# A hybrid state-space and attention layer on eight cores: one block of engine lists for both stages, and projection 12 moved behind the first outputs

## The chip, the cores and the metric

The kernel runs on all 8 NeuronCores of one Trainium2 chip. Cores 0 to 3 are on one die, 4 to 7 on the other. A time is device microseconds of the slowest core. Each core has five instruction lists that run side by side and meet through semaphores: TensorE (PE: matmuls; PEld: its weight loads), VectorE (DVE), ScalarE (ACT), GpSimd (POOL) and SyncE (SP), which issues all DMAs. An engine works through its own list in order: an instruction that waits holds up all that stands behind it.

## The reference

One layer over 4096 positions of width 1024, in float32. x is normalised and multiplied with one weight matrix, and the product is split into u, g_ssm, q, k, v and g_attn:

```python
z = _rmsnorm(h, norm_g[l]) @ w_in[l]
u, g_ssm, q, k, v, g_attn = jnp.split(z, SPLITS, axis=-1)
y_ssm = _s5_branch(u, ...) * jax.nn.silu(g_ssm)
y_attn = _swa_branch(q, k, v, attn_sinks[l], rel_bias) * jax.nn.silu(g_attn)
h = h + jnp.concatenate([y_ssm, y_attn], axis=-1) @ w_out[l]
return _rmsnorm(h, final_norm_g)
```

The S5 branch drives 32 groups of 16 channels, each into a complex diagonal state of 64, by a linear recurrence over all positions; then y = Re(C s) + D u, GELU and a sigmoid gate (a matmul with glu_w). The other branch is attention of 8 query heads on 2 key heads, in chunks of 64 queries that see their own chunk and the one before, with a bias by distance and a sink per head.

## The kernel before

Each core owns 512 positions and computes everything for them. It needs the state that the recurrence has reached before its first position, so the work has two stages, each with a block of engine lists of its own; at the end of a block all engines meet in a barrier.

**The past (method past, L267 on).** 14 blocks of 256 positions ahead of the core's own are multiplied with the u columns of w_in (piece 0, in two float16 parts, so three matmuls per product). The result u is weighted with powers of the state matrix and summed to one state per group. The last part runs 16 late pairs of groups (pair, L885; pair_state, L678), four sums of which count q_ready up to 4. Between the pairs TensorE projects u of the own positions (L945, four column blocks o; ScalarE moves them, L509, and counts u_moved up to TILES + 4), and SP stores them (u_t). In the same stretch pieces 1 and 2 of w_in (the q columns) are split into their float16 parts.

**The own positions (method own_tokens, L1016 on).** w_in comes in pieces; of each, ScalarE squares it (square_piece), TensorE spreads the sum (spread_energy), VectorE makes a scale of it (scale_piece, L221 to L238), ScalarE writes the high half row by row (piece_hi, L250) and VectorE the low half (piece_lo, L258; row k needs the high half of row k, and the high half of row k the low half of row k - 2). project(n) (L1230) multiplies: n = 0 to 3 are q, 4 to 6 k, v and the halo, 7 to 10 g_ssm, 11 to 14 g_attn; 11 and 12 use piece 6, 13 and 14 piece 7. project(n) writes acc half n % 2, and ScalarE's move(n) empties it. One projection is 24 matmuls of 512 columns.

At the start of this stage GpSimd makes a 4608-wide product (c_im, L1895), then the powers of the drive (L1878 to L1899), a memset (L1900) and an angle table (L1901). VectorE negates the sinks (minus_sink, a 128x8 operation recorded at L1609), multiplies output_powers (L1608, 4608 wide), prepares piece 3 and 4, adds the powers (L1626), prepares piece 5, and moves the taps (L1641) that TensorE makes (L1251) after project(8).

Then the recurrence over the own positions, in four quarters q of 8 groups. For each: drive_quarter(q) (L1274, 16 matmuls of 64 columns into d_ps half q % 2), ScalarE's move_drive(q), turn(2q) (L1285, a 512-column float32 matmul), VectorE's scan_quarter (L1659 to L1672; counts spread), turn(2q + 1), VectorE's finish_state (L1678; counts state_ready), outputs(q) (L1297, L1298, 64-column float32 matmuls) and ScalarE's move_y(q); SP stores y and loads it back in another layout for GELU. turn(2q + 1) waits for scan q, scan q for turn(2q), and outputs(q) for finish_state.

Attention: scores(n) (L1313), VectorE's soften(n) (L1687 to L1695), ScalarE's exponent(n) (L1490, L1492), GpSimd's norm, turn_weights, values. ScalarE's list has move(13) ahead of exponent(0), and GELU (L1551) behind exponent(3). After it come the gate unit (L1356), the output projection (project_out, L1366) and the final norm.

What sets the order is the text of the five lists. TensorE's, before, from project(9) on: project(9), drive_quarter(0), project(10), drive_quarter(1), turn(0), project(11), drive_quarter(2), project(12), turn(1), turn(2), outputs(0), drive_quarter(3), turn(3), turn(4), outputs(1), turn(5), turn(6), outputs(2), scores(0), project(13), turn(7), scores(1), outputs(3), scores(2), and so on.

## Time and profile before

| | |
|---|---|
| median of the runs | 497.66 us (497.65 to 497.67, 2 runs) |
| the profiled execution | 497.81 us, span of its slowest core (3) 495.8 us |
| spans of cores 0 to 7 | 485.2, 490.1, 483.2, 495.8, 493.9, 493.8, 495.4, 491.8 |
| mean granted clock of cores 0 to 7 | 0.956, 0.936, 0.959, 0.929, 0.937, 0.937, 0.939, 0.936 |
| busy on core 3 | PE 421.5 (85%), DVE 366.4 (74%), ACT 253.9 (51%), POOL 172.5 (35%) |
| chain that ended last, by engine | PE 22%, DVE 16%, issue 5%, ACT 5% |

The profile is one execution; times inside it are microseconds from the start of a core's span. The span is the time from the first to the last instruction of a core; what the execution took beyond it (about 2 us) lies around it. A line of the timeline gives start, length, engine, source line, operation, output and input tiles, the number of merged instructions, and in brackets the idle time before and what ended it. The granted clock is a share of TensorE's full clock: 1.00 is 2.4 GHz, 0.50 is 1.2 GHz. Tiles that share memory with an earlier tile may carry the earlier one's name (past_gate_attn is gate_attn).

### The profile page before, as it was taken

How to read it: one execution, taken by the hardware profiler on the slowest of the kernel's cores; microseconds unless marked ns; L12 is line 12 of the kernel's file. 1: busy time of each engine (PE TensorE's matmuls, PEld its weight loads, DVE VectorE, ACT ScalarE, POOL GpSimd, SP SyncE). 2: the span in 40 equal slices, each digit the busy share in tenths (PEclk: the TensorE clock that was granted, in tenths of full speed). 3: DMA queues.
4: the chain of work that ended last, by engine and by line, in shares of the span. 5: the costliest groups of instructions: out<-in, count | busy, mean ns of one | idle time of the engine just before them, and what ended most of it. 6: DMA issues, size and time to landing. Idle time of an engine off the chain costs nothing. (4 is left out here: it accounts for less than half of the span.)

```text
span 495.8 us, 5948 instructions; the slowest of 8 cores (483.2 to 495.8 us)
## 1 busy us (share of the span) xinstructions
PE 421.5 (85%) x2115; PEld 232.3 (47%) x2115; DVE 366.4 (74%) x594; ACT 253.9 (51%) x413; POOL 172.5 (35%) x173
## 2 busy tenths in 40 slices
PE   0298899988899999988849998899897996498994
PEld 0143344433455555554514474655585674144441
DVE  0466658989886879597999898895946699849552
ACT  2776579887744432422404556528124487837221
POOL 0001304731164263276859999280000033300000
PEclk9998999999899999988959999999765799699999
DMA  7988797654456222200089136232312316300051
GB/s 214 339 296 288 184 348 260 233 177 172 163 198 220 91 86 85 85 23 21 21 226 138 13 53 203 26 71 86 127 23 43 64 23 254 107 1 1 0 180 75
DMA packets 25333, 64.64 MB, mean 130 GB/s; under 512 B 14280, under 2 KB 16136, under 8 KB 19528
## 3 DMA queue, kind: packets, MB, share of 16 engines
q1 hardware_dynamic: 25304, 64.26, 42.5%
q8 instruction: 17, 0.28, 0.2%
q14 instruction: 12, 0.10, 0.1%
HBM read 58.20 MB, written 4.61 MB: 127 GB/s over the span
## 5 line engine op out<-in xcount | busy, mean ns | idle before, releaser
L881 PE MATMUL past_acc<-all_weights 128*128 128x512 f16 x448 | 138.1, 394 | 10.4 <-ACT past_u L449 5.9
L881 PE MATMUL past_acc<-all_weights,past_ring_lo 128*128 128x512 f16 x224 | 85.5, 387 | 0.0
L1230 PE MATMUL own_acc<-all_weights 128*128 128x512 f16 x312 | 72.3, 391 | 7.2 <-PEq L270 7.2
L881 PEld LDWEIGHTS past_acc<-all_weights 128*128 128x128 f16 x448 | 45.0, 103 | 65.1 <-issue 13.8
L250 ACT ACTIVATE all_weights<-all_weights,all_gain_scaled 128x256 f16<-128x256 f32 (+1 forms) x64 | 31.9, 529 | 54.7 <-DVE all_weights L258 28.3
L258 DVE SCALAR_TENSOR_TENSOR all_weights<-all_weights,all_gain_scaled 128x256 f16<-128x256 f32 (+1 forms) x64 | 52.4, 866 | 6.9 <-ACT all_weights L250 6.7
L1230 PEld LDWEIGHTS own_acc<-all_weights 128*128 128x128 f16 x312 | 31.0, 101 | 45.1 <-issue 12.4
L424 ACT ACTIVATE past_tok<-past_tok 128x1024 f32<-128x1024 f32 x32 | 33.4, 1045 | 10.9 <-DMA past_tok<-in_x_tok 10.9
L881 PEld LDWEIGHTS past_acc<-all_weights,past_ring_lo 128*128 128x128 f16 x224 | 22.2, 99 | 27.6 <-issue 2.1
L1891 POOL TENSOR_TENSOR own_toeplitz<-own_toeplitz,own_m 128x1024 f32<-128x1024 f32 x4 | 8.0, 2008 | 76.2 <-DVE own_m L1700 76.2
L449 ACT ACTIVATE past_u<-past_acc,past_unscale 128x512 f32<-128x512 f32 x26 | 17.6, 678 | 31.0 <-PE past_acc L881 30.9
L891 PE MATMUL past_v_ps<-past_u,past_powers 128*128 128x224 f32 x128 | 29.3, 364 | 4.0 <-DVE past_tok L690 4.0
L690 DVE TENSOR_TENSOR past_spun<-past_v_ps,past_e_cs 128x448 f32<-128x448 f32 x42 | 24.0, 616 | 11.3 <-PE past_v_ps L891 11.2
L823 POOL TENSOR_TENSOR past_spun<-past_spun 128x448 f32<-128x448 f32 (+2 forms) x24 | 21.4, 892 | 27.0 <-DVE past_spun L690 25.7
L823 POOL TENSOR_TENSOR past_tok<-past_tok 128x448 f32<-128x448 f32 (+2 forms) x33 | 25.2, 765 | 13.9 <-DVE past_tok L690 12.1
L781 POOL TENSOR_TENSOR past_energy<-past_token_ms 128x1 f32<-128x1 f32 x11 | 4.9, 448 | 67.0 <-ACT past_tok L424 67.0
L891 PEld LDWEIGHTS past_v_ps<-past_u,past_powers 128*128 128x128 f32 x128 | 24.0, 192 | 7.8 <-DVE past_tok L690 5.4
L553 DVE SCALAR_TENSOR_TENSOR past_ring_lo<-past_raw_two,past_guard,all_weights 128x2048 f16<-128x2048 f32 x9 | 21.9, 2436 | 5.3 <-ACT all_weights L434 5.2
L945 PE MATMUL past_acc<-all_weights 128*128 128x512 f16 x96 | 24.6, 414 | 0.0
L1366 PE MATMUL own_d_ps<-all_weights,own_toeplitz 128*128 128x512 f16 x96 | 22.2, 379 | 2.3 <-DVE all_weights L1011 2.3
L206 ACT ACTIVATE all_weights<-all_weights 128x1024 bf16<-128x1024 f32 (+1 forms) x16 | 18.6, 1160 | 7.7 <-DMA all_weights<-in_w 7.1
L1915 POOL TENSOR_TENSOR own_stat<-own_stat,all_cst 128x1 f32<-128x1 f32 x4 | 2.2, 553 | 57.6 <-DVE own_stat L1861 57.6
(280 smaller groups left out, 828.0 us busy)
## 6 DMA issues: line engine op xcount, KB each, us to landing
past_tok<-in_x_tok SPq DMA_DIRECT2D x16, 1024.0 KB, 8.7
past_raw_two<-in_x_t SPq DMA_DIRECT2D x11, 1024.0 KB, 6.6
all_weights<-in_w SPq DMA_DIRECT2D x9, 1024.0 KB, 6.2
all_weights<-in_x_t SPq DMA_DIRECT2D x5, 1024.0 KB, 7.7
past_u<-rows SPq DMA_DIRECT2D x4, 768.0 KB, 8.8
all_weights<-in_w_out SPq DMA_DIRECT2D x1, 2560.0 KB, 9.0
own_cos<-in_x_own SPq DMA_DIRECT2D x4, 512.0 KB, 7.4
out<-own_sin SPq DMA_DIRECT2D x8, 256.0 KB, 2.1
```

The costliest lines, as they stand in the source:

```text
L206: self.nc.scalar.activation(unused, raw[:, half * KT // 2:(half + 1) * KT // 2, :].rearrange("p k m -> p (k m)"), ACT.Square, accum_out=se ...
L250: self.nc.scalar.activation(hi[:, k, :], raw[:, k, :], ACT.Identity, scale=self.gain_scaled[:, p, k:k + 1]).then_inc(self.w_hi_done, 1)
L258: self.nc.vector.scalar_tensor_tensor(out=lo[:, k, :], in0=raw[:, k, :], scalar=self.gain_scaled[:, p, k:k + 1], in1=hi[:, k, :], op0=MUL, ...
L424: last = nc.scalar.activation(tok[:, b % 2, n], tok[:, b % 2, n], ACT.Square, accum_out=token_ms[:, b, n:n + 1])
L553: nc.vector.scalar_tensor_tensor(out=x_lo(b), in0=raw[b % 3], scalar=guard[:, b, 0:1], in1=x_hi(b), op0=MUL, op1=SUB).then_inc(lo_ready, 1)
L690: last = nc.vector.tensor_tensor(spun[:, x * 2 * HALF * GROUP:(x + 1) * 2 * HALF * GROUP].rearrange("p (g b h) -> p g b h", g=2, b=HALF), ...
L823: adding.link(nc.gpsimd.tensor_tensor(x[:, :, 0:half], x[:, :, 0:half], x[:, :, left - half:left], ADD))
L881: last = nc.tensor.matmul(acc[:, t % 2, :], x[:, b % 2, k, at], w[:, k, :], start=m == 0, stop=m == len(steps) - 1)
L891: last = nc.tensor.matmul(v_ps[:, n % 2, e * HALF * GROUP:(e + 1) * HALF * GROUP], powers[:, gr].rearrange("p v n -> p (v n)"), u[:, half ...
L945: last = nc.tensor.matmul(acc[:, o % 2, :], w[:, k, o * P:(o + 1) * P], x[:, k, :], start=m == 0, stop=m == len(steps) - 1)
L1230: last = nc.tensor.matmul(out, w[:, k, c0:c0 + P], x[:, k, :], start=m == 0, stop=m == last_step)
L1366: last = nc.tensor.matmul(out_ps[t % 2][:, half, :], c[:, k, t * P:(t + 1) * P], w[:, k, half * 512:half * 512 + 512], start=k == 0 and n ...
```

## The change

Two things at once.

A single block: both stages add their lists to one block, opened in build, so no barrier stands between them. Semaphores now live to the end of the kernel. What the barrier did is done by waits: SP's and GpSimd's second lists begin with a wait for q_ready 4; TensorE's project(0) and project(1) wait for the third and fourth move of own u, and the table matmul (the first use of other PSUM) for all pairs to be used and for the scale of piece 2. VectorE's first list ended with a wait for q_ready 4 already, and ScalarE's second list began with a wait for the stored u.

The order of the scans: in TensorE's list drive_quarter(2) and project(12) go behind outputs(0), drive_quarter(3) behind outputs(1), turn(7) and outputs(3) ahead of scores(0) and project(13). ScalarE's moves follow; rows 2 to 7 of piece 7's high half go behind move_y(3). In VectorE's list finish_state(1) and the second scan go ahead of measure_gate, the third scan ahead of the glu weights' rows, the fourth scan and finish_state(7) ahead of piece 7's rows, and minus_sink goes from the start of the stage to just ahead of soften(0).

```diff
     def build(self):
-        with ExitStack() as ctx:
+        with ExitStack() as ctx, ExitStack() as self.sems, self.nc.Block() as self.block:
...
+            self.u_moved, self.v_used, self.q_ready = u_moved, v_used, q_ready
...
-            block = ctx.enter_context(nc.Block())
+            block = self.block
...
             @block.sync
             def _(sp):
+                sp.wait_ge(self.q_ready, 4)
...
+                pe.wait_ge(self.u_moved, TILES + 3)
                 project(0)
+                pe.wait_ge(self.u_moved, TILES + 4)
                 project(1)
+                pe.wait_ge(self.v_used, GROUPS)
+                pe.wait_ge(self.piece_scale, 3)
                 pe.wait_ge(small_loaded, 48)
...
                 drive_quarter(1)
                 turn(0)
                 project(11)
-                drive_quarter(2)
-                project(12)
                 turn(1)
                 turn(2)
                 outputs(0)
-                drive_quarter(3)
+                drive_quarter(2)
+                project(12)
                 turn(3)
                 turn(4)
+                outputs(1)
+                drive_quarter(3)
                 pe.wait_ge(moved, 12)
                 self.spread_energy(pe, 7, last_top_ps)
-                outputs(1)
                 turn(5)
                 turn(6)
                 outputs(2)
+                turn(7)
+                outputs(3)
                 scores(0)
                 project(13)
-                turn(7)
                 scores(1)
-                outputs(3)
                 scores(2)
...
                 move(11)
+                move_y(0)
                 move_drive(2)
+                self.square_piece(act, 7)
                 move(12)
-                move_y(0)
-                self.square_piece(act, 7)
+                move_y(1)
                 move_drive(3)
-                move_y(1)
-                self.piece_hi(act, 7)
+                self.piece_hi(act, 7, range(0, 2))
+                move_y(2)
+                move_y(3)
+                self.piece_hi(act, 7, range(2, KT))
                 self.square_weights(act, out_weights, slice(0, early_rows), 0, w_out_early)
-                move_y(2)
                 self.weights_hi(act, glu_weights, 0, 2, 0)
                 self.weights_hi(act, glu_weights, 0, 3, 0)
                 move(13)
                 exponent(0)
-                move_y(3)
...
                 c.link(nc.vector.memset(rho[:, :, 0:1], 0.0))
-                ts(minus_sink[:, :], sink, -1.0, None, MUL, ALU.bypass)
                 output_powers()
...
                 scan_quarter(0)
+                finish_state(1)
+                scan_quarter(2)
                 v.wait_ge(moved, 11)
                 measure_gate(slice(0, 2))
-                finish_state(1)
-                scan_quarter(2)
-                measure_gate(slice(2, 4))
                 finish_state(3)
+                scan_quarter(4)
                 self.weights_lo(v, glu_weights, 0, 0, 0)
                 self.weights_lo(v, glu_weights, 0, 1, 0)
-                scan_quarter(4)
                 finish_state(5)
+                scan_quarter(6)
                 self.scale_piece(v, 7, last_top_ps)
+                finish_state(7)
                 self.piece_lo(v, 7)
-                scan_quarter(6)
+                measure_gate(slice(2, 4))
+                ts(minus_sink[:, :], sink, -1.0, None, MUL, ALU.bypass)
                 v.wait_ge(bias_in, 16 * 8)
                 v.wait_ge(mask_loaded, 16)
                 soften(0)
-                finish_state(7)
                 soften(1)
...
             def _(g):
+                g.wait_ge(self.q_ready, 4)
```

## Rows read from the trace of the kernel before

**Rows 1.** Timeline of TensorE and ScalarE around the barrier (columns as above).

```profile
246.32 1.02 PE L891 MATMUL past_v_ps<-past_u,past_powers 128*128 128x224 f32 x4 [1.61 <-DVE past_tok L690]
254.54 12.24 PE L1230 MATMUL own_acc<-all_weights 128*128 128x512 f16 x48 [7.20 <-PEq L270]
...
247.57 1.12 ACT L509 ACTIVATE past_raw_two<-past_acc,all_top 128x512 f32<-128x512 f32 x1
```

**Rows 2.** Timeline of VectorE and GpSimd behind the barrier.

```profile
253.57 0.42 DVE L772 TENSOR_TENSOR all_q_sum<-all_q_sum,past_raw_two 128x256 f32<-128x256 f32 x1
254.68 8.35 DVE L1609 TENSOR_SCALAR own_minus_sink<-all_par 128x8 f32<-128x8 f32 x1
263.06 5.77 DVE L1608 TENSOR_TENSOR own_ca<-all_bc,all_pw 128x4608 f32<-128x4608 f32 x1
...
254.53 8.47 POOL L1895 TENSOR_TENSOR own_mixed<-all_bc,all_pw 128x4608 f32<-128x4608 f32 x1 [4.80 <-POOLq L270]
262.96 1.05 POOL L1878 TENSOR_TENSOR own_w_in<-all_bb,all_pw 128x512 f32<-128x512 f32 x1
```

**Rows 3.** Timeline at piece 4, at piece 5's last rows, and at the first taps.

```profile
281.93 0.22 DVE L225 TENSOR_SCALAR all_top<-own_j_ps,all_gain_most 128x1 f32<-128x1 f32 x1 [1.46 <-PE own_j_ps L217]
305.15 4.39 DVE L258 SCALAR_TENSOR_TENSOR all_weights<-all_weights,all_gain_scaled 128x256 f16<-128x256 f32 x2 [0.18 <-ACT all_weights L250]
...
305.59 3.67 POOL L1901 TENSOR_TENSOR own_sin<-all_small,all_cst 128x2080 f32<-128x2080 f32 x1
...
306.46 1.92 PE L1251 MATMUL own_y_ps<-own_ca,all_bb 128*16 128x128 f32 x16
```

**Rows 4.** Timeline of TensorE through the scans.

```profile
342.95 1.89 PE L1274 MATMUL own_d_ps<-all_u_own,own_w_in 128*128 128x64 f32 x16
344.68 5.34 PE L1230 MATMUL own_acc<-all_weights 128*128 128x512 f16 x24
352.36 2.57 PE L1285 MATMUL own_j_ps<-own_mixed,all_cst 128*128 128x512 f32 x4 [2.34 <-DVE own_mixed L1672]
...
374.86 3.75 PE L1285 MATMUL own_j_ps<-own_mixed,all_cst 128*128 128x512 f32 x4 [2.90 <-DVE own_mixed L1672]
...
388.29 6.76 PE L1230 MATMUL own_acc<-all_weights 128*128 128x512 f16 x24
394.89 1.02 PE L1285 MATMUL own_j_ps<-own_mixed,all_cst 128*128 128x512 f32 x2
```

**Rows 5.** Stretches of core 3: each engine's busy time, granted clock (third column from the end).

```profile
353.50:361.40 7.90, 7.90 (x34) 6.98 (x34) 7.22 (x11) 0.07 (x1) 0.00 (x0) 0.51 0.28 110
...
368.20:371.80 3.60, 3.60 (x34) 3.60 (x33) 3.46 (x7) 0.00 (x0) 0.00 (x0) 1.00 0.00 0
...
378.70:385.20 6.50, 6.50 (x32) 6.45 (x31) 5.15 (x14) 5.61 (x9) 0.00 (x0) 0.50 0.00 1
```

**Rows 6.** Timeline of VectorE: the first scan's start, and the state of quarter 1.

```profile
346.81 0.42 DVE L1659 COPY own_rho<-all_small 128x504 f32<-128x504 f32 x1
...
366.99 0.69 DVE L1678 TENSOR_TENSOR own_mixed<-own_mixed,own_j_ps 128x512 f32<-128x512 f32 x1 [5.81 <-PE own_j_ps L1285]
```

**Rows 7.** Core 5: two stretches as in rows 5, and its project(13).

```profile
352.10:363.00 10.90, 10.71 (x69) 8.37 (x70) 10.13 (x14) 4.43 (x8) 0.00 (x0) 1.00 0.45 137
...
448.00:496.00 48.00, 38.92 (x149) 15.88 (x147) 16.73 (x29) 7.90 (x19) 2.21 (x4) 0.78 0.20 66
...
378.53 5.35 PE L1230 MATMUL own_acc<-all_weights 128*128 128x512 f16 x24
```

**Rows 8.** Timeline of ScalarE and VectorE: piece 7's rows, first exponent, GELU's table load.

```profile
379.06 0.91 ACT L250 ACTIVATE all_weights<-all_weights,all_gain_scaled 128x256 f16<-128x256 f32 x2 [6.47 <-DVE all_top L238]
...
382.86 0.88 DVE L258 SCALAR_TENSOR_TENSOR all_weights<-all_weights,all_gain_scaled 128x256 f16<-128x256 f32 x2 [0.18 <-ACT all_weights L250]
...
397.09 0.21 ACT L1490 ACTIVATE own_m<-own_m 128x8 f32<-128x8 f32 x1
...
414.11 1.28 ACT L1551 ACT_TABLE_LOAD   x1
```

More of the change, by code:

```diff
@@ L136, in sem @@
     def sem(self, ctx, *names):
-        got = [ctx.enter_context(self.nc.semaphore(f"{self.stage}_{n}")) for n in names]
+        got = [self.sems.enter_context(self.nc.semaphore(f"{self.stage}_{n}")) for n in names]
         return got if len(got) > 1 else got[0]
     def build(self):
-        with ExitStack() as ctx:
+        with ExitStack() as ctx, ExitStack() as self.sems, self.nc.Block() as self.block:
             self.cst = self.sb(ctx, "cst", [P, CONSTS])
@@ L322, in past @@
                 ctx, "rstd_ready", "diag_ready", "r_done", "xs_ready", "hi_ready", "lo_ready")
-            tile_done, u_moved, v_done, v_used, pooled_sums = self.sem(ctx, "tile_done", "u_moved", "v_done", "v_used", "pooled_sums")
+            tile_done, u_moved, v_done, v_used, pooled_sums, q_ready = self.sem(
+                ctx, "tile_done", "u_moved", "v_done", "v_used", "pooled_sums", "q_ready")
             dt_ready, decay_ready, mag_ready, ang_ready, trig_ready, theta_ready, theta_turned, rows_ready, rows_out = self.sem(
@@ L330, in past @@
                 ctx, "p_angle", "p_half", "p_trig", "p_ready", "e_angle", "e_half", "e_trig", "tables_ready")
-            q_ready, e_wound, signs_ready, b_ready = self.sem(ctx, "q_ready", "e_wound", "signs_ready", "b_ready")
+            e_wound, signs_ready, b_ready = self.sem(ctx, "e_wound", "signs_ready", "b_ready")
             pairs_at = {8: 3, 9: 2, 10: 3, 11: 3, 12: 3, 13: 2}
@@ L1125, in own_tokens @@
             turns = [(kind, q) for q in range(4) for kind in "ds"]
-            block = ctx.enter_context(nc.Block())
+            block = self.block
             @block.sync
             def _(sp):
+                sp.wait_ge(self.q_ready, 4)
                 with nc.allow_non_contiguous_dma(reason="small parameters"):
```

## Prediction

> **What bounds the kernel now.** I read the cores first (core 3 is slowest, 495.8 us), then the chain that ended last, then the timeline where that chain runs: at the change of blocks (247 to 310) and through the scans (337 to 415), and last the granted clock by stretches.
>
> At the change of blocks TensorE is done at 247.34 and stands still to 254.54 for the barrier [rows 1]. VectorE ends its last sum at 253.99, so the barrier costs VectorE 0.6 and TensorE 7.2. Behind it VectorE sets the pace: a 128x8 negation takes 8.35, ending with GpSimd's 8.47 product, and the 4608-wide product behind it ends at 268.83 [rows 2]. The reader should see that VectorE and GpSimd take turns there.
>
> Through the scans TensorE and VectorE pass one chain back and forth: a turn, a scan of 5.5 (346.81 to 352.3, where turn(1) starts), the next turn [rows 4, 6]. VectorE's 5.81 idle before 366.99 is TensorE at outputs(0) and drive_quarter(3), ahead of turn(3). How long TensorE takes hangs on its clock: outputs(1) took 3.6 at clock 1.00, outputs(2) 6.5 at 0.50 [rows 5].
>
> **The single block.** Removed: the barrier. project(0) now waits for the third move of u, project(1) for the fourth; the fourth was made from 247.6 to 248.7 and the third ahead of it [rows 1], so TensorE may start at 247.4 and need not stop between the two. That 7.2 is not the gain: VectorE, GpSimd and SP still wait for the past's last sum (q_ready). SP's three small loads and the eight loads of u_own queue behind that wait, as behind the barrier; TensorE needs them at the table matmul and at drive_quarter(0), and the former now meets them about when its two projections end. ScalarE's list starts with its old wait for the stored u. POOL has nothing ahead of its product.
>
> VectorE starts 0.5 earlier, and without the negation (moved to behind measure_gate, 0.2 there with GpSimd idle). Its product was held 0.95 by the GpSimd product that began at 262.96 and then ran 4.8 (264.01 to 268.83) [rows 2]. Now: 254.1 + 8.47 + 4.8 = 267.4, 1.4 earlier, in whichever order the two go. Next, piece 4: VectorE idled 1.46 there for TensorE [rows 3], whose projections 2 and 3 now lie well ahead; ScalarE's squares come 1.4 earlier too. Together about 2.4 at 281.9.
>
> What is late next: the last row of piece 5 waited from 305.6 to 309.5 for GpSimd's 3.67 table product [rows 3]. 2.4 earlier it starts ahead of that and VectorE is at the taps by 305. But TensorE's taps begin at 306.46 now [rows 3]; 2.4 earlier is 304.1, the first done a microsecond later. Its new idle after mix_state (over 3 us) can cost clock and up to 3.4. So the gain at the taps is between 4.6 and 1.1; if GpSimd gets ahead of the last row again, 0.5. I take 2.5, nearer to the slow taps, since idles of 2.3 and 2.9 were followed by half clock on core 3 elsewhere [rows 4, 5]. Bounds 0.5 and 4.6.
>
> The Trainium skill (SBUF — State Buffer, "SBUF: two separate sides") says that whichever of VectorE's two-input operation and GpSimd's starts first has the shared ports for the whole instruction. By that rule the last row saves all 3.9 or nothing. The trace agrees: it ended when GpSimd did [rows 3].
>
> **The new order.** Times are on the clock of before; the 2.5 comes off at the end.
>
> 1. Before, drive_quarter(2) and project(12) ran from 342.95 to 350.0, under the wait for the first scan [rows 4, 6]. Now turn(1) stands there and waits: 7.1 us of matmuls lose their cover and land between outputs(0) and turn(3). TensorE idles 9.4 instead of 2.3.
> 2. Clock: 2.34 of idle was followed by clock 0.51 on core 3, while core 5 had 1.00 over the same work [rows 4, 5, 7]. After 9.4 I take half clock on the slowest core. Over outputs(0) it stayed there [rows 5].
> 3. turn(1) 352.36 to 354.1: a turn takes about 0.9 at full clock (turn(7), 1.02 with its tail) and 1.7 at half (two took 3.75 with a wait) [rows 4]. finish_state(1) to 354.8. Second scan, 5.5, to 360.3. measure_gate no longer fills VectorE's wait, which costs nothing.
> 4. turn(2) to 355.8; outputs(0) 6.7, to 362.5; drive_quarter(2) twice its 1.7, to 365.9. project(12): 5.3 at full clock; project(13), begun at half clock, cost 1.4 more, and the first two at the boundary 1.6 more together (12.24 against 10.68) [rows 1, 4]. I take 2.1, to 373.3.
> 5. turn(3) 0.9, finish_state(3) done at 374.9, against 367.7 before [rows 6]. This is the step that decides.
> 6. Third scan to 380.4; meanwhile turn(4), outputs(1) 3.6 and drive_quarter(3) 1.7 fit to 380.5. turn(5), finish_state(5) (its 1.4 of weights rows lies beside the turns), to 382.5. Fourth scan to 388.0; outputs(2) beside it, to 386.2. turn(7), finish_state(7) behind the small steps of scale_piece(7), to 389.9.
> 7. outputs(3) 3.6, to 393.5. ScalarE then does move_y(3), 0.6, and only behind it rows 2 to 7 of piece 7: eight rows took 4.7 [rows 8], six take 3.6, so 397.8. project(13) waits for the last: to 403.1, against 395.05 [rows 4]: 8.1 later.
> 8. From project(13) on: move(13), the table load and four exponents stay behind it, soften(1) behind scores(1). First exponent to GELU's table load took 17.0 [rows 8]; I keep it. finish_state(7) and outputs(3) off the stretch behind it save nothing, since ScalarE's list still waits for project(13).
> 9. Other moves: SP's load of w_out waits for project(12), and the y stores wait behind that load, so y_moved(1), ready at 363, is stored from 373; GELU needs all of y only after the exponents, over 20 us after the last outputs, so nothing. If that cover went, it is the eight stores and a load, some 5 us.
> 10. TensorE idles three times around 386 to 398: 1.8 and 1.0 by turn(7), then 2.7 behind scores(0) for piece 7. On core 3 idles of 2.3 and 2.9 were each followed by half clock [rows 4, 5]. I take a second loss: outputs(3) 3.0 more and project(13) 1.4 more, 4.4. Bounds 0 and 6.
>
> Where no row shows it, full clock all through is the other bound of steps 2 to 5: turn(3) done at 365.5, finish_state(3) at 366.2, 8.7 earlier than in 5, so project(13) ends at 394.4, 0.65 ahead of before.
>
> A rule that speaks against the change: the Trainium skill (TensorE: Matmul & The Clock Gate, "What's actually happening") calls the throttled clock the default and says that activity releases it. By it step 2 holds, and the order costs 8.1 and not -0.65.
>
> Sum for the profiled execution: 497.81 - 2.5 + 8.1 + 4.4 = 507.8. It lies 0.15 over the median of the two runs, which changes nothing: 507.8 is 2.0% over 497.66.
>
> **Rivals.**
> - One loss of clock only (step 10 costs nothing): 497.81 - 2.5 + 8.1 = 503.4. For it: each of the idles by turn(7) is shorter than 2.3, and core 5 came through 2.3 unharmed. Against: the third is longer, and eight cores have to escape. 0.27.
> - Faster: the clock is full again before outputs(0), on every core. Then the order is -0.65 and the boundary decides: 494.7, or 492.6 with 4.6 there. For it: core 5 ran the whole stretch at 1.00 [rows 7]. Against: 9.4 of idle is longer than any idle in the rows behind which the clock was kept. It decides where finish_state(3) ends before 367.7. 0.10.
> - The late clock of another core. Core 5 had project(13) done at 383.9, yet ended at 493.8, so it took 109.9 from there where core 3 took 100.75, and its clock over the last 48 us was 0.78 [rows 7]. Before, it had 11 us to spare at that point; now all cores lose the cover alike. With one loss it would end 9 later than core 3: 512. For it: the record. Against: nothing ties that clock to this code. 0.18.
> - The change does not do what it says at the boundary (GpSimd ahead of the last row again): 2 more on any case, inside their ranges.
>
> **How the numbers follow.** The forecast, two losses of clock, has 0.45: 505 to 511 with the bounds of the boundary. One loss 0.27 (501 to 506), other core 0.18 (508 to 517), faster 0.10 (492 to 497). The range of 498 to 514 leaves out most of the fast case and the end of the third. What a measurement can tell from no change is about 2%, 487.7 to 507.6. Slower by more: 0.6 of the forecast, nearly all of the other core and little of one loss, 0.27 + 0.17 + 0.03 = 0.47. Faster by more: 0.03. Within: 0.50.
>
> **What would show it.** The boundary is right if TensorE's first projection starts at 247.4, VectorE's wide product ends near 267.4, and the first tap moves at 305 to 308. The order is right if TensorE idles over 9 us ahead of turn(1), the clock of outputs(0) is near 0.5, and VectorE's wait before finish_state(3) is near 12 us instead of 5.81. Step 10 is right if outputs(3) takes over 6 us. Wrong would be a full clock at outputs(0), or exponents that no longer start behind project(13); then the time is near or under that of before.

## The result and the profile after

The changed kernel takes 3.45% longer: the ratio to the kernel before is 1.0345 [1.0314, 1.0377], which on 497.56 us (median of 10 runs) is 514.7. In a second measurement, beside the last experiments, the ratio was 1.029 [1.0249, 1.0332]. The forecast was 507.8, with a range of 498 to 514. In some executions, whatever the kernel, two or more cores run at a granted clock of 0.81 for some 15 us or for far longer (the expectations below call it the long alternating clock), so the ratios leave the most disturbed executions out, and cores are compared below where they are free of it (undisturbed). The median of all 11 runs of the changed kernel is 518.57.

The profiled execution took 512.07 us. The cores of the profile after:

```profile
core: us from the first to the last instruction, mean granted TensorE clock
core 0: 505.6 us, clock 0.930
...
core 5: 510.3 us, clock 0.915
core 6: 497.7 us, clock 0.936
```

Core 5 is slowest. From the page, its engines, its clock in 40 slices, and its last chain by engine:

```profile
PE 427.1 (84%) x2115; PEld 234.8 (46%) x2115; DVE 363.4 (71%) x594; ACT 254.5 (50%) x413; POOL 173.8 (34%) x173
...
PEclk9998999999999999889988899995696658689999
...
PE 42%; DVE 27%; ACT 13%; issue 7%; DMA 7%; POOL 3%; SPq 1%; DVEq 0%; POOLq 0%; ACTq 0%
```

Busy times are as before within 6 us; the clock falls from its 28th slice (344 us, the first scan) on. The granted clock of core 5 by stretches (columns as in [rows 5]):

```profile
353.40:359.90 6.50, 6.50 (x32) 6.50 (x32) 5.77 (x7) 0.00 (x0) 0.00 (x0) 0.50 0.00 0
371.80:375.20 3.40, 3.40 (x33) 3.40 (x32) 3.23 (x6) 0.00 (x0) 0.00 (x0) 1.00 0.82 260
387.00:393.80 6.80, 6.80 (x32) 6.80 (x32) 0.88 (x2) 0.44 (x1) 0.00 (x0) 0.50 0.48 84
410.00:419.00 9.00, 5.87 (x31) 5.15 (x28) 7.86 (x14) 5.96 (x33) 3.45 (x2) 0.50 0.00 0
```

outputs(0), the first line, had 0.50 (before, the same outputs on core 3 had 0.51 [rows 5]); outputs(1) had 1.00; outputs(3) and the scores under the exponents had 0.50. TensorE on the same core, from the timeline:

```profile
245.50 10.52 PE L1233 MATMUL own_acc<-all_weights 128*128 128x512 f16 x48
...
277.36 1.01 PE L217 MATMUL own_j_ps<-all_energy,all_cst 128*128 128x1 f32 x4 [2.98 <-ACT all_weights L206]
278.23 8.04 PE L1233 MATMUL own_acc<-all_weights 128*128 128x512 f16 x24
...
349.61 3.78 PE L1288 MATMUL own_j_ps<-own_mixed,all_cst 128*128 128x512 f32 x4 [9.25 <-DVE own_mixed L1680]
...
359.90 3.62 PE L1277 MATMUL own_d_ps<-all_u_own,own_w_in 128*128 128x64 f32 x16
363.32 6.50 PE L1233 MATMUL own_acc<-all_weights 128*128 128x512 f16 x24
...
384.97 1.10 PE L1288 MATMUL own_j_ps<-own_mixed,all_cst 128*128 128x512 f32 x2 [1.94 <-DVE own_mixed L1680]
...
398.13 7.84 PE L1233 MATMUL own_acc<-all_weights 128*128 128x512 f16 x24 [1.11 <-DVE all_weights L258]
...
408.93 2.16 PE L1316 MATMUL own_d_ps<-past_k,past_q 64*128 64x128 f32 x16 [1.32 <-DVE own_toeplitz L1695]
414.22 1.97 PE L1330 MATMUL own_j_ps<-all_cst,own_toeplitz 128*128 128x128 f32 x8 [3.13 <-POOL own_toeplitz L1900]
...
419.14 4.99 PE L1233 MATMUL own_acc<-all_weights 128*128 128x512 f16 x12
```

At the boundary TensorE now runs into project(0) without a stop (before it stood 7.20 [rows 1]). Ahead of turn(1) it stands 9.25, and everything to turn(3) lies at half clock or behind work that was under the first scan: drive_quarter(2) 3.62, project(12) 6.50. VectorE's answer, on the same core:

```profile
252.74 12.97 DVE L1616 TENSOR_TENSOR own_ca<-all_bc,all_pw 128x4608 f32<-128x4608 f32 x1
...
306.69 0.68 DVE L1649 COPY own_mixed<-own_y_ps 16x512 f32<-16x512 f32 x1 [3.10 <-PE own_y_ps L1254]
...
344.07 0.42 DVE L1667 COPY own_rho<-all_small 128x504 f32<-128x504 f32 x1
...
370.79 0.69 DVE L1686 TENSOR_TENSOR own_mixed<-own_mixed,own_j_ps 128x512 f32<-128x512 f32 x1 [11.41 <-PE own_j_ps L1288]
...
395.06 0.88 DVE L258 SCALAR_TENSOR_TENSOR all_weights<-all_weights,all_gain_scaled 128x256 f16<-128x256 f32 x2 [7.18 <-ACT all_weights L250]
...
407.65 1.22 DVE L1695 TENSOR_TENSOR own_toeplitz<-own_d_ps,past_bias 128x1024 f32<-128x1024 f32 x1 [4.94 <-PE own_d_ps L1316]
```

The wait ahead of finish_state(3) is 11.41 (before 5.81 [rows 6]). Piece 7's rows wait 7.18 for ScalarE, whose list has move_y(3), and so the end of outputs(3), ahead of them. soften(1) waits 4.94 for scores(1), which stand behind project(13).

From landmark to landmark, the slowest cores of the two profiled executions (core 3 before, core 5 after):

| stretch | before | after | difference | forecast |
|---|---|---|---|---|
| start to the past's last sum | 253.99 | 252.34 | -1.65 (another core) | 0 |
| last sum to first scan | 92.82 | 91.73 | -1.1 | -2.5 |
| first scan to end of project(13) | 48.24 | 61.90 | +13.7 | +12.5 |
| to the first exponent | 2.04 | 2.04 | 0 | 0 |
| to GELU's table load | 17.02 | 17.47 | +0.5 | 0 |
| to the end of the span | 81.69 | 84.82 | +3.1 | 0 |
| around the span | 2.01 | 1.77 | -0.2 | 0 |
| sum | 497.81 | 512.07 | +14.3 | +10.0 |

### The profile page after: what moved, and what is told of

Read it like the earlier page. It is cut to its first block, busy times and chain, and to the rows that moved or that the text cites. A ratio compares the mean times of both kernels' runs of the same rounds, so it can differ in the third digit from the quotient of the medians.

```text
span 510.3 us, 5941 instructions; the slowest of 8 cores (497.7 to 510.3 us)
## 1 busy us (share of the span) xinstructions
PE 427.1 (84%) x2115; PEld 234.8 (46%) x2115; DVE 363.4 (71%) x594; ACT 254.5 (50%) x413; POOL 173.8 (34%) x173
## 4 chain that ended last, share of the span: by engine, by line
PE 42%; DVE 27%; ACT 13%; issue 7%; DMA 7%; POOL 3%; SPq 1%; DVEq 0%; POOLq 0%; ACTq 0%
PE past_acc L883 12%; PE own_acc L1233 8%; DMA past_tok<-in_x_tok 4%; PE own_d_ps L1369 4%; DVE all_weights L258 3%; PE past_v_ps L893 3%; DVE own_ca L1616 3%; DVE own_mixed L1616 2%; DMA all_cst<-in_cst 2%; PE own_j_ps L1369 2%; PE past_acc L947 2%; DVE past_u L525 2%; ACT all_weights L250 2%; POOL past_tok L825 2%; DVE past_ring_lo L555 2%
## 5 line engine op out<-in xcount | busy, mean ns | idle before, releaser
L883 PE MATMUL past_acc<-all_weights 128*128 128x512 f16 x448 | 135.3, 387 | 11.8 <-ACT past_u L451 6.5
L883 PE MATMUL past_acc<-all_weights,past_ring_lo 128*128 128x512 f16 x224 | 84.3, 381 | 0.1
L1233 PE MATMUL own_acc<-all_weights 128*128 128x512 f16 x312 | 79.4, 418 | 1.1 <-DVE all_weights L258 1.1
L258 DVE SCALAR_TENSOR_TENSOR all_weights<-all_weights,all_gain_scaled 128x256 f16<-128x256 f32 (+1 forms) x64 | 49.3, 817 | 13.4 <-ACT all_weights L250 13.0
L1233 PEld LDWEIGHTS own_acc<-all_weights 128*128 128x128 f16 x312 | 33.2, 108 | 44.1 <-issue 14.2
L783 POOL TENSOR_TENSOR past_energy<-past_token_ms 128x1 f32<-128x1 f32 x11 | 6.2, 564 | 66.1 <-ACT past_tok L426 66.1
L947 PE MATMUL past_acc<-all_weights 128*128 128x512 f16 x96 | 24.7, 414 | 0.0
L206 ACT ACTIVATE all_weights<-all_weights 128x1024 bf16<-128x1024 f32 (+1 forms) x16 | 18.6, 1161 | 7.7 <-DMA all_weights<-in_w 7.1
L1369 PE MATMUL own_j_ps<-all_weights,own_toeplitz 128*128 128x512 f16 x96 | 22.2, 379 | 0.0
```

The source lines that it names most:

```text
L258: self.nc.vector.scalar_tensor_tensor(out=lo[:, k, :], in0=raw[:, k, :], scalar=self.gain_scaled[:, p, k:k + 1], in1=hi[:, k, :], op0=MUL, ...
L883: last = nc.tensor.matmul(acc[:, t % 2, :], x[:, b % 2, k, at], w[:, k, :], start=m == 0, stop=m == len(steps) - 1)
L947: last = nc.tensor.matmul(acc[:, o % 2, :], w[:, k, o * P:(o + 1) * P], x[:, k, :], start=m == 0, stop=m == len(steps) - 1)
L1233: last = nc.tensor.matmul(out, w[:, k, c0:c0 + P], x[:, k, :], start=m == 0, stop=m == last_step)
L1369: last = nc.tensor.matmul(out_ps[t % 2][:, half, :], c[:, k, t * P:(t + 1) * P], w[:, k, half * 512:half * 512 + 512], start=k == 0 and n ...
```

## The experiments

In each the question is where the first scan stands, and how long the stretch from there to the end of project(13) is. The table gives that stretch for the profiled cores without the clock of 0.81 in it; it is read from two timeline rows per core, the first copy into own_rho and the last projection ahead of the exponents.

| kernel | first scan to end of project(13), us |
|---|---|
| before | 37.2 to 48.2 |
| changed, both measurements | 55.9 to 62.0 |
| single block alone | 42.4 to 48.2 |
| order alone | 55.2 to 61.8 |
| changed, with filling matmuls ahead of turn(1) | 54.4 to 55.9 |
| changed, rows of piece 7 ahead of move_y(3) | 54.6, 59.8 |
| changed, project(13) back | 54.6 to 55.0 |
| changed, four waits filled | 50.0 to 50.8 |
| changed, TensorE's order back | 41.9 to 44.2 |
| single block, two waits filled | 35.7 |
| single block, seven waits filled | 35.7 |

**The two halves alone.** The single block without the new order:

```diff
-            block = ctx.enter_context(nc.Block())
+            block = self.block
...
+                pe.wait_ge(self.u_moved, TILES + 3)
                 project(0)
(the lists of the scans as before, minus_sink at its old place)
```

> The kernel before with the single block alone (its waits, no change of order; the sinks' negation stays where it was). If the new order is what costs (my theory), this is 1 to 2.5 us faster than before: 495 to 497 us, with the first tap moved 1 to 4 us earlier after the past's last sum. If the missing barrier is what costs (rival: other clock, other contention at the boundary), it is 508 us or more.

Measured: a ratio of 0.9953 [0.9887, 1.0018], and 495.5 and 497.3 us in the two executions with no core under a mean clock of 0.936. On core 4, VectorE's last sum and its first scan:

```profile
258.14 0.42 DVE L774 TENSOR_TENSOR all_q_sum<-all_q_sum,past_raw_two 128x256 f32<-128x256 f32 x1
...
348.36 0.42 DVE L1666 COPY own_rho<-all_small 128x504 f32<-128x504 f32 x1
```

From the end of the last sum to the first scan the kernel before takes 92.6 to 92.8 on every core. The block alone takes 89.8 on cores 4 and 6, 92.4 on core 7 and 92.8 on core 5. So it is worth 3.0 us on two of the four undisturbed cores, and 0.4 and nothing on the others.

The order without the block:

```diff
                 project(11)
-                drive_quarter(2)
-                project(12)
                 turn(1)
...
(all lists of the scans and minus_sink as in the changed kernel, the two blocks and the barrier as before)
```

> The kernel before with the new order alone, both blocks and the barrier kept. My theory: all of the loss is here, 512 to 518 us, with project(13) ending 12 to 14 us later after the first scan's start than before (48.2). Rival, that the boundary costs: within 3 us of 497.6.

Measured: 1.0387 [1.0334, 1.044], an interval that overlaps the changed kernel's. The loss is in the order. Its TensorE on core 4:

```profile
346.38 3.78 PE L1285 MATMUL own_j_ps<-own_mixed,all_cst 128*128 128x512 f32 x4 [9.25 <-DVE own_mixed L1673]
...
385.16 3.09 PE L1313 MATMUL own_d_ps<-past_k,past_q 64*128 64x128 f32 x16
389.36 6.68 PE L1230 MATMUL own_acc<-all_weights 128*128 128x512 f16 x24 [1.10 <-DVE all_weights L258]
```

The wait of 9.25, and the half clock at scores(0) (3.09; 1.71 at full clock), come without the single block too.

**Is it the order of project(12)?** The changed kernel with two steps back:

```diff
                 project(11)
+                drive_quarter(2)
+                project(12)
                 turn(1)
                 turn(2)
                 outputs(0)
-                drive_quarter(2)
-                project(12)
```

> The changed kernel with drive_quarter(2) and project(12) put back ahead of turn(1); everything else of the new order stays. My theory, that these 7.1 us lost their cover and the idle lost the clock: the wait before finish_state(3) falls from 11.4 us to under 5, and the time to 500 to 506 us; what is left over 496 is the rest of the order (outputs(3) and piece 7's rows ahead of project(13)). Rival, that the loss lies in the rest of the order or in the last stage's clock: 510 us or more.

Measured: 515.21 us, in the rival's range, but in its profile all eight cores ran at 0.81 for a time, so the time decides nothing. VectorE's wait ahead of finish_state(3) did fall as the theory has it, to between 0.31 and 1.04 on all eight cores. Cores free of 0.81, in other executions, spanned 492.9 to 498.6, where the changed kernel's span 497.7 to 510.3. That points the way of the theory; TensorE's whole old order, below, settles it.

**Is it the clock?** The changed kernel with matmuls whose result nobody reads, in the wait ahead of turn(1):

```diff
                 project(11)
+                warm(36)      # 36 x 128x512 f16 into acc half 0
                 turn(1)
```

> The changed kernel with 36 extra matmuls of 512 columns between project(11) and turn(1), into the accumulator half that project(12) overwrites later; they are not part of the result and fill 7.8 us of the 9.3 us for which TensorE stood idle, so that only its clock differs. My theory (half of the loss is clock): granted clock 1.0 over outputs(0), project(12) ends 7 to 9 us earlier, and the time is 503 to 508 us. Rival, that the uncovered work alone costs: no less than 511 us though the clock is full.

Measured: 517.37, with two or more cores at 0.81 in most executions, and 505.78 in one without. On its undisturbed cores the third scan starts 20.1 after the first (21.6 to 27.6 in the changed kernel), and project(13) ends after 54.4 to 55.9. Core 4, by windows:

```profile
346.20:351.80 5.60, 5.51 (x36) 4.24 (x36) 4.04 (x7) 0.00 (x0) 0.00 (x0) 1.00 0.00 0
375.50:383.00 7.50, 6.91 (x32) 6.90 (x32) 1.42 (x3) 1.12 (x3) 0.00 (x0) 0.53 0.35 56
```

outputs(0) are back at 1.00: the wait ahead of turn(1) was what cost them their clock. outputs(3), behind the idle time by turn(7), still lie at about half: the second loss of step 10 comes by itself, and was not touched.

Then the same in all four waits of the changed kernel:

```diff
+                warm(36, acc[:, 0, :], 11)
                 turn(1)
...
+                warm(8, acc[:, 0, :], 13)
                 turn(7)
+                warm(3, acc[:, 0, :])
                 outputs(3)
                 scores(0)
+                warm(18, acc[:, 0, :])
                 project(13)
```

> The changed kernel with matmuls of no use in each of TensorE's waits of the stretch: 36 ahead of turn(1), 8 ahead of turn(7), 3 ahead of outputs(3) and 18 ahead of project(13). Theory (both losses are clock lost after TensorE's waits): the clock stays full to the end of project(13), which ends 47 to 49 us after the first scan, as my bound of full clock has it, instead of 56.7 to 61.9; the time is 500 to 504. Rival (uncovered work sets the time and the clock only a little of it): 53 us and more, 508 or more.

Measured: 520.01, ratio 1.0488 [1.0369, 1.0606]; but four to eight cores stood at 0.81, and no core of the profile was free of it. The same kernel again:

> The changed kernel with matmuls of no use in TensorE's four waits, a second look, for a core that the long alternating clock leaves alone. Theory (at full clock the new order costs only the 7.1 us of uncovered matmuls and the rows behind the last output): on such a core project(13) ends 47 to 49.5 us after the first scan, where the single block with the same matmuls has 35.7 and the changed kernel 56.7 to 61.9. Rival (the loss isn't clock): 53 us and more on such a core too.

Measured: 507.79, ratio 1.0146 [1.0093, 1.0199]; the profile has 0.81 for some 15 us at a time on some cores only, behind or ahead of the stretch. On core 2:

```profile
347.00 1.99 PE L1294 MATMUL own_j_ps<-own_mixed,all_cst 128*128 128x512 f32 x4 [1.49 <-DVE own_mixed L1690]
...
382.25 4.06 PE L1242 MATMUL own_acc<-all_weights 128*128 128x512 f16 x18
386.14 5.34 PE L1233 MATMUL own_acc<-all_weights 128*128 128x512 f16 x24
```

project(13) ends 50.0 after the first scan, over the 47 to 49.5 expected, with full clock throughout (outputs(3) 1.00, project(13) 5.34). The last filling is too long: VectorE's last row ends at 384.75, and project(13) starts at 386.14. Without these 1.4 it is 48.6, an estimate. So at full clock the new order needs 48.6 where the old order needs 35.7 (below): 12.9 us by work without cover and by the rows behind the last outputs. Half clock adds 13.3 more on the slowest core, to 61.9.

**What stands ahead of project(13)?** First only ScalarE's list:

```diff
                 move_drive(3)
-                self.piece_hi(act, 7, range(0, 2))
                 move_y(2)
+                self.piece_hi(act, 7)
                 move_y(3)
-                self.piece_hi(act, 7, range(2, KT))
```

> The changed kernel with one edit undone: ScalarE takes all eight rows of piece 7 between move_y(2) and move_y(3), and not six of them behind move_y(3). Theory (TensorE's matmuls ahead of project(13) set the time, the rows only fill the last wait): the rows are done about 5 us earlier, TensorE's wait of 1.1 before project(13) goes, and project(13) ends 1 to 2 us earlier after the first scan than the 56.7 to 61.9 of the changed kernel: 1 to 2 us faster than it, 513 where the ratio of the changed kernel gives 514.7. Rival (the rows behind the last output move are what holds project(13), my step 7): the first exponent comes 4 us or more earlier and the time falls to 510 or less.

Measured: 518.04, ratio 1.0433 [1.0327, 1.0539], with 0.81 on most cores. On cores 0 and 1 project(13) ends 59.8 and 54.6 after the first scan, 2.1 and some 2.5 earlier than on changed cores with the same first half, and begins right behind scores(0):

```profile
396.85 3.09 PE L1316 MATMUL own_d_ps<-past_k,past_q 64*128 64x128 f32 x16
399.87 6.78 PE L1233 MATMUL own_acc<-all_weights 128*128 128x512 f16 x24
```

So the rows only fill the last wait; outputs(3) and scores(0) at half clock end 1 us ahead of them. Then TensorE's list too:

```diff
                 outputs(2)
-                turn(7)
-                outputs(3)
                 scores(0)
                 project(13)
+                turn(7)
                 scores(1)
+                outputs(3)
(piece 7's rows all behind move_drive(3), move_y(3) behind exponent(0), finish_state(7) behind soften(0))
```

> The changed kernel with project(13) put back ahead of turn(7) and outputs(3), ScalarE's rows of piece 7 and VectorE's finish_state(7) as before that; drive_quarter(2) and project(12) stay behind outputs(0). Theory: project(13) no longer waits for turn(7) and the last outputs, and ends 52 to 54 us after the first scan instead of 56.7 to 61.9; the last outputs lie under the exponents as before, so nearly all of that is kept: 505 to 509. Rival (what is moved behind project(13) holds up scores and GELU): half or more is given back, 511 to 515.

Measured: 512.29, ratio 1.0317 [1.0204, 1.043], in the rival's range, with a few cores at 0.81; the others of the profile span 497.8 to 503.4. Core 0:

```profile
394.39 8.13 PE L1233 MATMUL own_acc<-all_weights 128*128 128x512 f16 x24 [6.15 <-DVE all_weights L258]
...
410.75 1.09 PE L1330 MATMUL own_j_ps<-all_cst,own_toeplitz 128*128 128x128 f32 x8 [0.39 <-POOL own_toeplitz L1899]
412.44 1.71 PE L1316 MATMUL own_d_ps<-past_k,past_q 64*128 64x128 f32 x16 [0.59 <-DVE own_toeplitz L1694]
```

project(13) ends 55.0 after the first scan, though the third scan starts as late as on core 5 of the changed kernel (27.6): 6.9 are saved, where 8 to 10 were expected, since VectorE's rows, behind scan 4, now hold TensorE for 6.15 and project(13) still runs at half clock. And what came behind it is back: the waits among the scores are 0.39 and 0.59 again, scores and transposes take 1.71 and 1.09. The first exponent to GELU itself (behind its table load of 1.28) takes 18.3 and GELU to the end 80.5 to 80.6, as on core 3 before (18.3, 80.4; 18.8, 83.5 on core 5 after).

**Is it VectorE's order?** The changed kernel with both of TensorE's moves taken back, so that of the new order drive_quarter(3) behind outputs(1) and VectorE's scans ahead of its other work remain:

```diff
                 project(11)
+                drive_quarter(2)
+                project(12)
                 turn(1)
...
(and all of the edit of the experiment before)
```

> The changed kernel with TensorE's old order for project(12), drive_quarter(2), project(13), turn(7) and outputs(3): drive_quarter(3) behind outputs(1), the scans ahead of the rows of the weights and the gates, minus_sink and the single block stay as changed. Theory (TensorE's two moves are the whole loss, the moves on VectorE cost nothing): project(13) ends 37 to 48 us after the first scan on undisturbed cores as before, and the time is that of the single block alone, 495 to 500. Rival (VectorE's new order loses too): 50 us and more, 503 to 508.

Measured: 496.83, ratio 0.9909 [0.9877, 0.994]; the stretch takes 41.9 to 44.2. The loss is TensorE's two moves with what was moved along. VectorE's order cuts both ways: the fourth scan starts 23.0 to 25.5 after the first (31.1 to 36.9 before), but piece 7's rows now come behind it, and TensorE waits 6.13 to 6.15 for them ahead of project(13). The slowest core of the profile has 44.2 (before 48.2), but no core keeps the 37.2 to 37.4 that four cores had before.

**The old order, filled.** The single block alone with filling matmuls in two waits:

```diff
                 project(12)
+                warm(9, y_ps[:, 1, :])
                 turn(1)
...
                 outputs(1)
+                warm(12, acc[:, 0, :], 13)
                 turn(5)
```

> The single block alone, with the old order of TensorE, and matmuls of no use in two of TensorE's waits: 9 ahead of turn(1) (wait 2.34 in the kernel before) and 12 ahead of turn(5) (2.9). Theory (TensorE's idle time is followed by half clock, and that is the 37.3 to 48.2 us by which the cores differ between the first scan and the end of project(13)): on undisturbed cores the stretch takes 37.3 to 38 everywhere, the slowest core gains 6 to 10 us, and the time is 487 to 491 against 495 to 497 for the single block alone: faster than before by about 1.5%. Rival (the half clock comes whatever TensorE does in these waits): the stretch still takes 42 to 48 on some cores and the time stays at 495 to 498.

Measured: the stretch takes 35.7 on all six undisturbed cores, where the block alone has 42.4 to 48.2. The one execution with no core at 0.81 took 491.4 (487 to 491 expected); in the others two or more cores were at 0.81, and the median is 500.47. On core 5:

```profile
348.01 2.11 PE L1242 MATMUL own_y_ps<-all_weights 128*128 128x512 f16 x9
350.51 1.98 PE L1294 MATMUL own_j_ps<-own_mixed,all_cst 128*128 128x512 f32 x4 [0.40 <-DVE own_mixed L1687]
...
375.28 5.35 PE L1233 MATMUL own_acc<-all_weights 128*128 128x512 f16 x24 [0.61 <-DVE all_weights L258]
...
390.44 3.09 PE L1322 MATMUL own_d_ps<-past_k,past_q 64*128 64x128 f32 x16
```

The turns come through at full clock, but half clock came later here, at scores(2) (3.09), and part of the gain went. So five more waits were filled: 3 ahead of project(13), 4 ahead of outputs(3), and two, three and three wide float32 ones (0.9 us each) ahead of the y bound, gate_unit(0) and the second bound:

```diff
                 scores(0)
+                warm(3, acc[:, 0, :])
                 project(13)
                 turn(7)
                 scores(1)
+                warm(4, acc[:, 0, :])
                 outputs(3)
...
+                warm_late(2, acc[:, 1, :], 14)
                 pe.wait_ge(y_top_ready, 2)
...
+                warm_late(3, acc[:, 1, :], 14)
                 gate_unit(0)
+                warm_late(3, acc[:, 0, :], 15)
```

> The single block with the old order and matmuls of no use in seven of TensorE's waits: those of before (9 ahead of turn(1), 12 ahead of turn(5)), 3 ahead of project(13), 4 ahead of outputs(3), and two or three wide ones each ahead of the y bound, gate_unit(0) and the second bound. Theory: the half clock that came behind the waits of 0.6 to 0.9 at project(13) and outputs(3) on some cores goes too, from the first exponent to GELU all undisturbed cores take 18.6 to 20.2 and not up to 22.0, and the stretch behind GELU 78 to 80.5 instead of 80.5 to 83.6; undisturbed cores 478 to 487, the time where no core is disturbed 487 to 489, about 2% under the kernel before. Rival (what lies behind project(13) doesn't hang on the clock): 489 to 492 as with two waits filled.

Measured: 492.13, ratio 0.982 [0.9776, 0.9865]: 1.8% faster than the kernel before. Core 5:

```profile
380.34 5.35 PE L1233 MATMUL own_acc<-all_weights 128*128 128x512 f16 x24
...
398.80 2.76 PE L1233 MATMUL own_acc<-all_weights 128*128 128x512 f16 x12
...
416.64 2.75 PE L1370 MATMUL own_acc<-past_q,all_weights 128*128 128x512 f16 x12 [0.66 <-DVE past_q L1825]
```

The half of project(14) takes 2.76 (4.99 in the changed kernel), gate_unit(0) 2.75. The first exponent to GELU is 18.6 on all eight cores (20.2 to 22.0 on the undisturbed ones with two waits filled). GELU to the end is 79.5 to 81.3 on six (78 to 80.5 expected), and 85.5 and 84.7 on cores 0 and 1, which had 0.81 there. The time misses the 487 to 489 expected, and not by the 0.81 alone: core 5, at 1.00 behind GELU, still spans 488.2, and the fastest execution took 489.64. What the five further fillings are worth is shown by the stretch to GELU, not by the time.

**The changed kernel again,** beside these, on their chip:

> The changed kernel once more, beside the experiments and on their chip. Theory: on cores without the long alternating clock the stretch from the first scan to the end of project(13) takes 56.7 or 61.9 us and nothing between, as in its first profile, the cores' spans are 497 to 514, and cores with it stand at 512 to 520; the time is 512 to 520. Rival (the first measurement was of a special chip): other lengths of the stretch, and a time below 508.

Measured: 515.0. Lengths of 55.9 to 57.9 on seven cores and 62.0 on one: the two groups are there, though the shorter one is a band of 2 us rather than one length.

## Why the forecast came out as it did

**The order, steps 1 to 7 with 10: 1.2 us over the forecast in sum.** On core 5 TensorE stood 9.25 ahead of turn(1) (forecast 9.4), outputs(0) had half clock, finish_state(3) was done 27.4 after the first scan (28.1), finish_state(7) 42.8 (43.1), outputs(3) 49.9 (46.7 and step 10's 3.0), the last row 54.0 (51.0 and 3.0). Single terms were off and partly cancel: project(12) took 6.50 for 7.4, the wait for piece 7's rows 1.11 for 2.7 (scores(0), at half clock, ran longer ahead of it), and project(13) 7.84 for 6.7. The filled kernels show the cause: with the waits filled the clock stays, outputs(0) and (3) are back at 1.00. The bound of full clock all through, -0.65 against core 3 before, measures +0.4 (48.6 against 48.24). So my split of the loss was a matter of the core chosen: the old order takes 35.7 at full clock (with the single block), core 3 lost 12.5 against that already, and the changed kernel loses 13.3 against its own 48.6. With full clock in both, 12.9 of the 13.7 remain: the uncovered work and the rows behind the last outputs.

The Trainium skill (TensorE: Matmul & The Clock Gate, "What's actually happening") has the throttled clock as the default that activity releases. The trace agrees: 0.50 behind the 9.25, 1.00 where the same wait holds matmuls.

**Step 8 failed.** It kept the stretch behind project(13) as it was; on core 5 it grew by 3.6 (0.5 to GELU's table load, 3.1 behind it), the largest miss of the sum. Before, turn(7) and outputs(3) stood among the scores; outputs(3), 3.8 us of matmuls on core 3, filled the time between scores(1) and scores(2). Then came only short waits, on core 3 before:

```profile
403.29 1.09 PE L1327 MATMUL own_j_ps<-all_cst,own_toeplitz 128*128 128x128 f32 x8 [0.39 <-POOL own_toeplitz L1891]
404.97 1.71 PE L1313 MATMUL own_d_ps<-past_k,past_q 64*128 64x128 f32 x16 [0.59 <-DVE own_toeplitz L1687]
```

With outputs(3) moved ahead of project(13), TensorE stands 1.32 and 3.13 among the scores, its clock from 410 to 419 is 0.50, project(14)'s first half takes 4.99 for 2.76, and VectorE, waiting for it, reaches the bound of y 2.2 later behind GELU. The waits alone cost less: six cores have them too (1.32 and 3.47 on core 0), but their project(14) half takes some 3.5, and the stretch is only some 1.2 longer than on core 3 before. Taking project(13) back restored both stretches. I had looked only at which engine waits for project(13), not at TensorE's own idle time behind it.

**The boundary term, 2.5, came out on four cores and not on the slowest.** From the last sum to the first scan cores 0, 1, 6 and 7 gained 2.4 to 2.6, core 2 0.9 and core 5 1.1 (against core 3 before); core 4 lost 0.9 and core 3 lost 4.6. VectorE's wide product ended 13.4 after the last sum on core 5, as forecast. The wait of 1.46 for TensorE at piece 4, which was to go, did not: 1.05 of it stayed on core 5. The forecast had the load that the table matmul needs (in_one_hot) arrive as its two projections end. TensorE waited 1.84 for it on core 5, and 7.43 and 7.50 on cores 3 and 4, where it landed 10.0 and 10.1 us after its issue (2.8 to 7.9 before); VectorE then stood 4.54 and 4.76 at piece 4. TensorE and VectorE on core 3:

```profile
263.31 0.79 PE L1396 MATMUL own_y_ps<-past_gate_attn,own_table 32*8 32x192 f32 x2 [7.43 <-DMA past_gate_attn<-in_one_hot]
...
281.76 0.22 DVE L225 TENSOR_SCALAR all_top<-own_j_ps,all_gain_most 128x1 f32<-128x1 f32 x1 [4.54 <-PE own_j_ps L217]
```

No run tests why the load is late on some cores. Core 5 came to my low bound by the way I gave for it: 2.98 idle behind mix_state, then project(4) in 8.04 for 24 matmuls (5.34 before). On core 3 GpSimd also came first at piece 5's rows after all, two rows taking 3.56 (of 0.88 elsewhere):

```profile
304.18 3.56 DVE L258 SCALAR_TENSOR_TENSOR all_weights<-all_weights,all_gain_scaled 128x256 f16<-128x256 f32 x2 [0.73 <-ACT all_weights L250]
```

Before, one row was held so on the slowest core [rows 3]. The Trainium skill's rule on who starts first (SBUF — State Buffer, "SBUF: two separate sides") held both ways: on core 5 the last row had started when GpSimd began at 303.55 and ended at 303.59, on core 3 GpSimd had begun at 303.38.

**The rest lies in the cores.** These terms make 512.07 out of 507.8. The other undisturbed executions took 511.0 to 515.6, since the time is that of the worst of eight cores, and I followed one. Core 3 after started its first scan at 349.6, 5.5 later than core 5, but had the shorter stretch (56.2); with core 5's way from there it would have ended 5.5 later than core 5, at 517.6 with what lies around the span. That the ratio gives 514.7, over the range, is the miss of step 8 and of the boundary term, and that draw.

**The rivals.** One loss of clock only (503.4; by its terms a stretch of 56.3) has the size that six of eight cores showed, 56.2 to 56.8, but not the way: they had both losses, the first a short one (core 0's half clock ended at some 357, core 5's at some 365). Core 5, one of the two with 62, set the time. The late clock of another core (512) did not show in the profiled execution. The faster case fell: no core kept its clock over the 9.25. GpSimd ahead of the row again happened, on one core.

Left open: why in the first measurement the changed kernel's executions were disturbed by 0.81 far more often than those before (its runs reached 537.88, the others 498.24). On the chips of the experiments all kernels were.

## What to carry to other kernels

A matmul that fills a wait of TensorE is worth its own time and, here, the clock of what follows; whoever moves it away should count the idle time that arises on TensorE itself, behind the move as well as at it. Matmuls into unused PSUM, put into TensorE's waits, kept the clock here: in the single block with the old order the stretch took 35.7 us on every undisturbed core, where it took 42.4 to 48.2 without them, and block and fillings together made the kernel 1.8% faster than the one before. And a forecast for eight cores has to take the worst of eight draws: the sum of one core is its lower end.

## What the runs showed of the hardware

The granted clock shows a third level here, 0.81, which held for some 15 us on core 0 of the second run with four waits filled (0.81 from 306 to 318, 1.00 from 321 on), and from 272 to past 416 on core 0 of the single block with two waits filled. In the latter:

```profile
core 0: us, PE busy (x) PEld busy (x) DVE busy (x) ACT busy (x) POOL busy (x), PEclk, DMA share, GB/s
320.00:340.00 20.00, 19.12 (x98) 11.61 (x99) 18.97 (x28) 8.84 (x18) 13.20 (x3) 0.81 0.39 60
...
core 2: us, PE busy (x) PEld busy (x) DVE busy (x) ACT busy (x) POOL busy (x), PEclk, DMA share, GB/s
320.00:340.00 20.00, 19.50 (x106) 10.94 (x104) 15.76 (x23) 8.99 (x14) 9.15 (x3) 1.00 0.38 94
```

Core 1 is as core 0, core 3 as core 2, with the same work at the same time. The 0.78 of core 5 before, over its last 48 us [rows 7], is this level with some half clock. The Trainium skill (TensorE: Matmul & The Clock Gate, "Seeing it yourself") tells of a peak-current limit that takes a whole die to 13/16 of the clock, which is 0.81. The level agrees; that it takes a whole die does not: here it took two cores of four.
